# Two boundaries of a squared-ReLU MLP: the out-projection's seam reordered, and loads and high parts between the MLP's two products reordered

**Trace summary.** The page is one execution under the profiler, slowest core; times in us unless marked ns, Lnnn a source line. Parts: engine busy times, 40 slices in busy tenths (PEclk is TensorE's granted clock), DMA queues, the critical chain, the costliest instruction groups (busy, mean ns, idle before and its releaser), DMA issues. The chain is left out here.

```text
span 3705.0 us, 47123 instructions
## 1 busy us (share of the span) xinstructions
PE 3322.2 (90%) x17666; PEld 2775.3 (75%) x17666; DVE 2034.1 (55%) x2855; ACT 1502.0 (41%) x2636; POOL 1734.5 (47%) x1170
## 2 busy tenths in 40 slices
PE   7898997898679998999988999788895999989997
PEld 4676875787568887888867677677774888878886
DVE  3147555875845543455552774487666545444456
ACT  3212154773555554211152113367525555531114
POOL 3336554201356564655464474530025565565542
PEclk8999999999889999999999999899997999999998
DMA  8577548513146567666317664664212565676651
GB/s 278 215 237 223 189 136 205 127 68 94 46 146 208 197 213 270 243 211 216 114 51 250 221 206 158 191 136 123 72 46 90 200 215 202 230 283 223 206 171 57
DMA packets 407016, 645.32 MB, mean 174 GB/s; under 512 B 23927, under 2 KB 237157, under 8 KB 405510
## 3 DMA queue, kind: packets, MB, share of 16 engines
q1 hardware_dynamic: 333314, 489.48, 40.8%
q10 hardware_dynamic: 73476, 152.83, 12.1%
HBM read 413.89 MB, written 219.94 MB: 171 GB/s over the span
## 5 line engine op out<-in xcount | busy, mean ns | idle before, releaser
L3271 DVE SCALAR_TENSOR_TENSOR XT<-PS,ADA,XT 128x512 f32<-128x512 f32 (+1 forms) x552 | 375.0, 688 | 386.5 <-PE PS L1915 237.3
L1116 POOL TENSOR_TENSOR RH<-RAW,ONE 128x512 fp32r<-128x512 f32 x144 | 154.6, 1094 | 448.5 <-PE PS L1385 233.0
L1385 PE MATMUL PS<-HH,RH 128*128 128x512 f32 (+1 forms) x1208 | 281.0, 377 | 22.2 <-issue 13.6
L1336 POOL TENSOR_TENSOR DAA<-DW,DAA 128x1024 fp32r<-128x1024 f32 x64 | 152.9, 2398 | 282.9 <-ACT DAA L2585 282.9
L1385 PEld LDWEIGHTS PS<-HH,RH 128*128 128x128 f32 x1208 | 210.2, 199 | 97.0 <-issue 64.6
L1270 POOL TENSOR_TENSOR UOA<-UW,UOA 128x512 fp32r<-128x512 f32 x128 | 164.7, 1307 | 202.5 <-ACT UOA L2567 198.8
L1385 PE MATMUL PS<-HL,RH 128*128 128x512 f32 (+1 forms) x1208 | 258.7, 357 | 0.0
L1385 PE MATMUL PS<-HH,RL 128*128 128x512 f32 (+1 forms) x1208 | 254.8, 353 | 0.0
L3081 DVE TENSOR_REDUCE STAT<-PS 128x1 f32<-128x1280 f32 (+1 forms) x160 | 203.6, 1276 | 79.9 <-PE PS L1729 76.9
L1270 POOL TENSOR_TENSOR UOS<-TSS,UOS 128x512 fp32r<-128x512 f32 x128 | 166.3, 1299 | 141.7 <-ACT UOS L2567 139.3
L1385 PEld LDWEIGHTS PS<-HL,RH 128*128 128x128 f32 x1208 | 206.9, 193 | 33.2
(11 more groups left out here) (338 smaller groups left out, 8239.7 us busy)
## 6 DMA issues: line engine op xcount, KB each, us to landing
hidden_scratch<-UNIT SPq DMA_DIRECT2D x136, 512.0 KB, 3.2
HH<-hidden_scratch SPq DMA_DIRECT2D x122, 512.0 KB, 4.1
HL<-hidden_scratch SPq DMA_DIRECT2D x122, 512.0 KB, 5.0
hidden_scratch<-XU SPq DMA_DIRECT2D x108, 512.0 KB, 3.4
ADW<-in_w_ada_dram ACTq DMA_DIRECT2D x80, 512.0 KB, 5.7
UW<-in_w_mlp_dram SPq DMA_DIRECT2D x32, 1024.0 KB, 6.8
DW<-in_w_mlp_dram SPq DMA_DIRECT2D x32, 1024.0 KB, 5.2
RAW<-const_dram SPq DMA_DIRECT2D x52, 512.0 KB, 4.1
```

The source lines that it names most:

```text
L1116: nc.gpsimd.tensor_tensor(RH[:, s, part], RAW[:, p, part], ONE[:].broadcast_to([128, 512]), ALU.mult)\
L1336: P.tensor_tensor(d_a(name, 1), d_raw_a(name), d_a(name, 0).bitcast(F32), ALU.subtract)\
L1385: mm = pe.matmul(out, w[:, s, k * 128:(k + 1) * 128], m(k), start=(n == 0 and k == 0), stop=(n == 2 and k == KT - 1))
L3271: V.scalar_tensor_tensor(x, PS[:, d_bank(g, ph, j), half:half + tn], ADA[:, A_G2 + k, COND[q]:COND[q] + 1], x, ALU.mult, ALU.add).then_inc ...
```

**Old kernel.**

| | before |
|---|---|
| median of 3 runs (lowest to highest) | 3703.42 us (3692.11 to 3703.91) |
| the profiled execution: its time, its span | 3707.0 us, 3705.0 us |
| TensorE busy; VectorE, ScalarE, GpSimd busy | 3322.2 us (90%); 55%, 41%, 47% |
| mean granted TensorE clock | 0.953 of full speed |
| idle before P1, P7, P6 of the first pair, layer 0 | 9.94, 12.76, 9.26 us |
| idle before R0, P3, then P7 of the second pair | 5.61, 3.16, 7.76 us |
| idle inside the second product's first R phase, layer 0 | 14.54 us |
| granted clock, 1000 to 1100 us; 1100 to 1400 us | 0.80; 1.00 |

**Computes.**

```python
def _layer(x, cond, pl, lambda_init, rope=None, ctx_kv=None):
    ...
    y, k, v = _token_mixers(h, pl, lambda_init, rope, ctx_kv)       # ends in "@ pl['w_out']"
    x = _layer_norm(DEEPNORM_ALPHA * x + g1 * y, pl['ln1_g'], pl['ln1_b'])
    h = x * (1 + sc2) + sh2
    m = jnp.square(jax.nn.relu(h @ pl['w_mlp1'])) @ pl['w_mlp2']    # width 1024 -> 4096 -> 1024
    x = _layer_norm(DEEPNORM_ALPHA * x + g2 * m, pl['ln2_g'], pl['ln2_b'])
    return x, k, v
```

**Change tried.** Seam: the normalization of Q1 is worked off sooner on VectorE; the sums and squares of the prompt's chunk leave the evacuation loop and come after T1's low parts; all low parts of T1 to T4 are made by VectorE (T1's and T3's were GpSimd's); the first pair runs P1, P2, P7, P6, P5, P4, P3, R0, R1 on TensorE, and the prompt's statistics are summed on it after P5; x's second half is stored in four pieces. Between the products: the high parts of A21 and A22 are made right after those of A11 and A12; BP and B11 are loaded after the store of the last pair's B11, and the other blocks and reloads of x after the stores of B12 and BP, in the order in which they are read. Buffers are moved to match (ACC1 of the prompt, squares of the prompt in SQP).

```diff
-U_PHASES = [["P1", "P2", "P7", "P6", "P5", "R0", "P4", "P3", "R1"],
+U_PHASES = [["P1", "P2", "P7", "P6", "P5", "P4", "P3", "R0", "R1"],
             ["P1", "P7", "P6", "P2", "P5", "R0", "P4", "P3", "R1"]]
+SEAM_OUT = [x for x in OUT_ORDER if x[1] < 2] + [x for x in OUT_ORDER if x[1] == 2]
...
                 load_pair(0)
                 load_pair(1)
-                for q in range(2):
-                    t0, tn = CHUNKS[q]
-                    sp.wait_ge(xn_ready.sem, xn_ready.at(l, 8 * (q + 1)))
-                    sp.dma_start(x_d[:, :, t0:t0 + tn], XT[:, :, t0:t0 + tn]).then_inc(xm_out[q].sem, 16)
+                sp.wait_ge(xn_ready.sem, xn_ready.at(l, 8))
+                sp.dma_start(x_d[:, :, Q0], XT[:, :, Q0]).then_inc(xm_out[0].sem, 16)
+                for i in range(4):
+                    sp.wait_ge(xn_ready.sem, xn_ready.at(l, 8 + 2 * i + 2))
+                    sp.dma_start(x_d[:, i::4, Q1], XT[:, i::4, Q1]).then_inc(xm_out[1].sem, 16)
                 load_pair(2)
                 for p in range(PAIRS):
                     last = p == PAIRS - 1
                     for name in U_OUT[p][:3]:
-                        if last and name == "B11":
-                            load_b(0, "BP")
-                            load_b(0, "B11")
-                            load_b(0, "T1")
-                            load_b(0, "T4")
                         store_out(p, name)
                         if last and name == "B11":
                             for unit in (2, 3):
                                 sp.wait_ge(unit_out[unit].sem, unit_out[unit].at(l, 16 * in_unit(unit, PAIRS)))
                             sp.wait_ge(xp_io.sem, xp_io.at(l, 16))
                             sp.dma_start(XT[:, :, LS:T], x_d[:, :, LS:T]).then_inc(xp_io.sem, 16)
-                            load_b(0, "B21")
-                            load_b(0, "T2")
+                            load_b(0, "BP")
+                            load_b(0, "B11")
                     if last:
                         sp.wait_ge(u_phase.sem, u_phase.at(l, u_phase_at(p, "P5")))
                         reload_x(0, 0, 0)
-                        sp.wait_ge(u_phase.sem, u_phase.at(l, u_phase_at(p, "P4")))
-                        reload_x(1, 4, 0)
-                        reload_x(2, 4, 1)
-                        load_b(0, "T3")
-                        load_b(0, "B22")
-                        reload_x(3, 0, 1)
                     for name in U_OUT[p][3:]:
...
                         store_out(p, name)
+                        if last and name == "B12":
+                            load_b(0, "B21")
+                            reload_x(1, 4, 0)
...
+                load_b(0, "T2")
+                load_b(0, "T3")
+                reload_x(2, 4, 1)
+                load_b(0, "T1")
+                load_b(0, "T4")
+                reload_x(3, 0, 1)
+                load_b(0, "B22")
...
                         if p == 0:
                             if ph == "P1":
                                 pe.wait_ge(h_ready.sem, h_ready.at(l, 8))
+                                pe.wait_ge(o_evac.sem, o_evac.at(l, 21))
+                            if ph == "P2":
+                                pe.wait_ge(o_evac.sem, o_evac.at(l, 23))
+                            if ph in ("P7", "P6", "P5", "P4"):
+                                pe.wait_ge(t_lo.sem, t_lo.at(l, 4 * ("P7", "P6", "P5", "P4").index(ph) + 4))
+                            if ph == "R0":
                                 pe.wait_ge(o_evac.sem, o_evac.at(l, 24))
-                            if ph == "P7":
-                                pe.wait_ge(t_lo_pool.sem, t_lo_pool.at(l, 4))
-                            if ph == "P6":
-                                pe.wait_ge(t_lo_dve.sem, t_lo_dve.at(l, 4))
-                            if ph == "P5":
-                                pe.wait_ge(t_lo_pool.sem, t_lo_pool.at(l, 8))
-                            if ph == "R0":
                                 pe.wait_ge(h_ready.sem, h_ready.at(l, 16))
-                            if ph == "P4":
-                                pe.wait_ge(t_lo_dve.sem, t_lo_dve.at(l, 8))
                             if ph == "P3":
                                 pe.wait_ge(b22_lo.sem, b22_lo.at(l, 4))
...
-                        if p == 0 and ph == "P2":
-                            norm_sums(l, 0, 2, 4)
+                        if p == 0 and ph == "P5":
+                            pe.wait_ge(xn_ready.sem, xn_ready.at(l, 16))
+                            norm_sums(l, 0, 2, 6)
...
                 for at, (n, q) in enumerate(OUT_ORDER):
-                    square_of(0, at, q, n, o_evac.at(l, at + 1))
+                    if q < 2:
+                        square_of(0, SEAM_OUT.index((n, q)), q, n, o_evac.at(l, at + 1))
                     if (n, q) == (2, 1):
                         mean_squared(l, 0, 0, 4)
                     if (n, q) == (3, 1):
                     if (n, q) == (7, 1):
                         h_tiles(l, 0, 0, 3, 6)
                     if (n, q) == (2, 2):
-                        h_tiles(l, 0, 0, 6, 8)
-                    if (n, q) == (3, 2):
+                        h_tiles(l, 0, 0, 6, 7)
                         mean_squared(l, 0, 1, 6)
+                        h_tiles(l, 0, 0, 7, 8)
                     if (n, q) == (3, 2):
                         u_high(0, "A11")
+                        u_high(0, "A12")
+                        deviation(l, 0, 1)
                     if (n, q) == (4, 2):
-                        deviation(l, 0, 1)
-                        u_high(0, "A12")
+                        raw_of_first(0, 4)
                     if (n, q) == (5, 2):
                         u_high(0, "S3")
-                    if (n, q) == (6, 2):
-                        raw_of_first(0, 4)
-                        u_high(0, "S2")
-                    if (n, q) == (7, 2):
-                        raw_of_first(4, 8)
+                u_high(0, "S2")
+                raw_of_first(4, 8)
                 u_high(0, "S1")
...
-                    S.activation(HH[:, 4 + i, Q1], x, ACT.Identity, scale=scale, bias=bias)
-                    S.activation(HLF[:, i, Q1], x, ACT.Identity, scale=scale, bias=bias).then_inc(b22_hi.sem, 1)
+                    S.activation(HLF[:, i, Q1], x, ACT.Identity, scale=scale, bias=bias)
                     act.wait_ge(xn_ready.sem, xn_ready.at(l, 8 + 2 * i + 2))
                     S.activation(HHF[:, i, Q1], XT[:, i, Q1], ACT.Identity, scale=HSB[0][:, 0, i, 0:1],
                                  bias=HSB[0][:, 1, i, 0:1]).then_inc(t_raw.sem, 1)
+                    S.activation(HH[:, 4 + i, Q1], x, ACT.Identity, scale=scale, bias=bias).then_inc(b22_hi.sem, 1)
...
-                second_half(0)
-                second_half(1)
-                mean_squared(l, 0, 2, 4)
-                second_half(2)
-                second_half(3)
+                for i in range(4):
+                    second_half(i)
+                for i in range(4):
+                    t_high("T3", i)
                 keep(0, "P1", 0)
                 for i in range(4):
-                    t_high("T3", i)
+                    t_high("T2", i)
                 u_high(0, "S4")
                 for i in range(4):
-                    t_high("T2", i)
-                deviation(l, 0, 2)
-                for i in range(4):
                     t_high("T1", i)
+                keep(0, "P7", 1)
+                u_high(0, "A22")
+                for n in range(8):
+                    square_of(0, 16 + n, 2, n, o_evac.at(l, 24))
+                keep(0, "P6", 2)
+                mean_squared(l, 0, 2, 6)
                 for i in range(4):
                     t_high("T4", i)
-                u_high(0, "A22")
+                deviation(l, 0, 2)
                 u_high(0, "A21")
...
-                    keep(p, "P7", 1)
+                    if p:
+                        keep(p, "P7", 1)
                     if p == 0:
-                        keep(p, "P6", 2)
                         h_tiles(l, 0, 2, 0, KT)
...
                     else:
                         out_high(p - 1, "BP")
                         u_high(p + 1, "A11")
                         u_high(p + 1, "A12")
                     else:
-                        d_high(0, "A11")
-                        d_high(0, "A12")
+                        for name in ("A11", "A12", "A21", "A22"):
+                            d_high(0, name)
                     result_out(p, "B21")
...
-                        d_high(0, "A21")
-                        d_high(0, "A22")
...
-                    add_sums(at, n, q)
+                    if q < 2:
+                        add_sums(SEAM_OUT.index((n, q)), n, q)
...
-                    if (n, q) == (4, 2):
+                    if (n, q) == (3, 2):
                         variances(l, 0, 1, 6)
                         centre(l, 0, 1, 6, 0, 4)
+                    if (n, q) == (4, 2):
```

(87 more changed lines are left out.)

**Effect.** The kernel needs nearly the same time, 0.15% less.

The changed kernel takes 3694.47 us (median of 20 runs, 3688.36 to 3697.95) against 3698.37 us before (20 runs, 3692.11 to 3705.84). The ratio is 0.9985, 95% interval 0.998 to 0.9991: 5.5 us less, between 3.3 and 7.4. 25 us were forecast.

The account below looks back on a forecast made before the run. TensorE was taken to bound the kernel (90% busy), leaving only idle time to win: 10.5 us between the products plus 2 us at the seam, 12.5 us in each of two layers, 25 us: 3678 us, range 3656 to 3696 us.

Parts of the forecast that it names:

- High parts of A21 and A22 earlier: Between the MLP's products: made ahead of B21 on ScalarE, they end TensorE's wait of 14.54 us.
- The price of the reordered loads: Between the MLP's products: one landing of 4.1 us lost on T1 or B22, leaving 10.5 us won per layer.
- The seam: Out-projection to MLP: most of what P1 to P4 gain becomes idle time; 2 us won per layer, between -4 and +10.
- the early low parts of T: At the seam: VectorE, freed of the prompt's sums, has T3, T2 and T1 some 12 us sooner.
- the early C22: At the seam: gives about 1 us back against the prompt's normalized tiles, which end within 3 us of before.

**Why the forecast of 25 us came out as 5.5 us.**

**Main cause.** The time between the MLP's products is set by a full DMA queue, so the 14.5 us wait that the change removed was mostly replaced. After the change TensorE waits 8.9 us for loads at the second product's fourth phase, P6, and the stage (from a fixed matmul at the end of the last pair to one in the second group) is only 4.6 and 4.4 us shorter in the two layers. In 45 us around the boundary the DMA engines moved 16.10 MB and were busy in nearly all. One more transfer of 1 MB, which nothing waits for, raised the 8.9 us to 11.4 and lengthened the stage by 2.8 and 2.7 us.

**High parts of A21 and A22 earlier: right.** The forecast said that TensorE's wait for them would vanish, and it did; with this part alone the kernel took 3689.28 us against 3696.04 (ratio 0.998).

**The price of the reordered loads: this step failed, and it is the larger error.** The forecast charged the new order of the loads with one landing of 4.1 us per layer, on T1 or B22, hence 10.5 us won per layer; 4.5 were won, and the wait came at T2's reader. Three things were missed. First, 4.1 us was the median of the whole run; in this stage a part of 512 KB took 9.5 to 11.1 us from issue to landing, because it stood behind others, each 1.35 us. The forecast should have counted megabytes in the queue ahead of each block. Second, the four T blocks share one counter, and the first reader waits for all four: T2 had landed at 1460.49 us and its product started at 1471.44, just behind T4's landing at 1471.31. Third, the clock behind a wait was put at nothing: removing the old wait of 14.5 us won 16.6, and the new one of 8.9 us cost 11.8, with a granted clock of 0.86 in the 14 us behind the old and 0.81 behind the new, where it had been 1.00. The first two could be read beforehand, the first in the trace of before (17.22 MB in 45 us, 10.2 us to land a part), the second in the code.

**The shared counter is where the wait stood, not what it cost.** With two counters the wait at P6 fell to 0.18 us, and 6.68 us came up before P5 and 2.01 us in the next group's first phase: 8.87 in all. The kernel took 3693.2 us (ratio to before 0.9993, against 0.9985 of the changed kernel): no gain. P5 needs S1's parts, which ScalarE makes behind the gains of the last x reload, at the end of the same queue. With these parts made ahead of the gains as well, the wait moved to the next group's weights (7.45 us) and the stage became 1.0 and 3.1 us shorter than with the counters alone. Three limits stand within a few us, and all hang on transfers of one queue; the last also needs 20 us of GpSimd for the weights' low parts and sums. The Trainium skill, "DMA: Bandwidth & Descriptors", section "Where 436 GB/s comes from", puts the ceiling of the SBUF ports at 435 GB/s and says that about 358 GB/s bind for transfers between HBM and SBUF. Here most slices read 380 GB/s and more, up to 421, above the second figure and under the first, and the measurement decides; the mean of the 45 us, with gaps, is 358.

**The seam: right in mechanism, wrong in sign.** The forecast said that the early low parts of T would be given back, because the second pair hangs on the prompt's normalized tiles, and allowed 2 us of gain per layer. P7 did start 14 us sooner. But, counted from the start of the prompt's out-projection, the last prompt tile came after 78.5 us, against 78.3 before, the prompt's product R0 started after 80.0 us, against 79.7, and the second pair's last long wait, before its P6, ended after 110.9 us, against 110.7. From a fixed matmul of the out-projection to one in the last pair the kernel lost 1.0 and 1.3 us, and with this part alone it stood at 1.000 of before. The 1 us expected from the early C22 did not arrive: B22 began 0.96 us sooner behind B11, and ScalarE then waited 1.08 us for B11's store to leave the buffer. The rest of the 1.0 us was lost right behind the last wait: TensorE, busy throughout, did 14 matmuls in 6 us at a granted clock of 0.50, before 20 at 0.75. The size is less sure than the sign: the five kernels with this seam lost 0.8 to 2.4 us in a layer, while the one with the old seam differed from before by -0.2 and +0.5 us. That the tiles are the cause was tested: with the second pair's weight sums taken out from between the tiles and B11, the kernel took 3684.78 us (ratio 0.9967), the seam 3.0 and 2.9 us less than in the changed kernel.

**The sum.** 2 x (10.5 + 2) us were forecast; the stages give 4.6 + 4.4 - 1.0 - 1.3 = 6.7 us, and the timed runs 5.5 (3.3 to 7.4). The base moved too: the forecast started from 3703.42 us, the median of three runs, and twenty runs put it at 3698.37.

**What to carry to other kernels.**

Where a stage moves many megabytes, first divide them by the rate that its full slices show: 16.10 MB at some 390 GB/s are 41 us here. By this estimate no order of loads and parts makes that stretch much shorter while the same bytes move. A waiting engine names only the last of several limits, so before pricing its removal, work out when the next input is there, and check which transfers count on the same semaphore. When an early part of a stage is sped up, find the chain that releases its last wait; if the change touches none of that chain, the gain turns into idle time further on. And price a wait of TensorE with the clock behind it: here it added 2 to 3 us to each.

**What the runs showed of the hardware that was not expected.**

With the second pair's sums made early on GpSimd, VectorE's four subtractions for T1 took 5.74 us where they took 3.57. One by one (durations in ns, least, median and most), all four of the changed kernel first, then the last three with the sums early:

```profile
L3187 DVE TENSOR_TENSOR XR<-XT,TH x4: 677/678/1759, 996.5 to 999.4; 128x512 fp32r<-128x512 f32 x4
...
L3198 DVE TENSOR_TENSOR XR<-XT,TH x3: 1759/1759/1766, 996.8 to 1000.2; 128x512 fp32r<-128x512 f32 x3
```

A subtraction takes 0.68 us, or 1.76 us when it starts beside an instruction of GpSimd. In the changed kernel one of the four does so, with the sums early three, and each ends 0.55 us after the GpSimd instruction beside it. A copy on VectorE beside the third sum took 1.35 us for 0.28 and ended 0.15 us after the sum. GpSimd's instructions take 1.6 to 1.7 us there and 1.3 elsewhere. The Trainium skill, "SBUF — State Buffer", section "SBUF: two separate sides", says that the port pair shared by VectorE and GpSimd is an exclusive lock, taken also by a VectorE instruction with two SBUF inputs against a GpSimd instruction that reads SBUF, and that the loser blocks for the whole instruction. The trace agrees: the subtractions have two SBUF inputs and finish only once GpSimd's instruction has.

Executions also drift by several us in stages that no change touched: the 20 timed runs of before lie between 3692.11 and 3705.84 us, and at matmul 4500 the eight kernels profiled here stood between 938.15 and 946.71 us with the same work of TensorE up to that point. For effects of a few us, counted places in the program told more than spans.
